# Start of a hybrid encoder layer: the filter network's chain and the order of the first loads and TensorE blocks are rearranged

## What was changed

Angles are formed in turns: the first operation on a product scales it and adds a start that was made once, a rounded copy is taken off, and the sine's own scale turns it back; the three subtractions of parts of pi and the clamp go. The phases of the sine tables are made on VectorE instead of GpSimd, whose iotas come first. The first load is split, with the last layer's weights in a part of its own. x is loaded before the second condition chunk, and the fourth condition chunk is loaded in two halves, each waited for by itself. On TensorE all `mlp` products come ahead of the condition chunks; `ada(0)` stands between the two halves of the filters, `ada(1)` between the two groups of spectra, and `xT3` after `ada(3)`. ScalarE copies out the spectra before it normalises x. Banks, and the order in which they are emptied, follow.

```diff
@@ banks and order @@
-    jobs += [(f"spectrum0{j}", "act") for j in SPECTRUM_ORDER]
-    jobs += [("xT0", "act"), ("xT1", "dve"), ("xT2", "act"), ("xT3", "dve")]
-    jobs += [("ada0", "act"), ("ada1", "act"), ("ada2", "dve"), ("ada3", "dve")]
+    jobs += [(f"spectrum{o}{j}", "act") for o in range(2) for j in SPECTRUM_ORDER]
+    jobs += [("xT0", "act"), ("xT1", "dve"), ("xT2", "act")]
+    jobs += [("ada0", "act"), ("ada1", "act"), ("ada2", "dve"), ("ada3", "dve"), ("xT3", "dve")]
     jobs += [(f"modcol{i}", "dve") for i in range(4)]
-    jobs += [(f"spectrum1{j}", "act") for j in SPECTRUM_ORDER]
-START_BANKS = [0, 1, 2] + [3, 0, 1, 2, 3, 0, 1, 2] + [3, 0, 1, 2] + [3, 0, 1, 2] + [4, 5, 6, 7] * 3
+START_BANKS = [0, 1, 2] + [3, 0, 1, 2] * 4 + [3, 0, 1] + [4, 5, 6, 7] + [2] + [4, 5, 6, 7]
-    EVICTIONS.insert(EVICTIONS.index("spectrum12"), _name)
+    EVICTIONS.insert(EVICTIONS.index("cg0"), _name)
@@ SyncE @@
-            sp.dma_start(filter_net, a["filter_net"]).then_inc(mlp_landed, 16)
+            sp.dma_start(filter_net[:, NET_Z:], a["filter_net"][:, NET_Z:]).then_inc(mlp_landed, 16)
             sp.dma_start(vec[:, :, :], a["columns"].rearrange("p (i j) -> p i j", j=P)).then_inc(vec_landed, 16)
+            sp.dma_start(filter_net[:, 0:NET_Z], a["filter_net"][:, 0:NET_Z]).then_inc(w4_landed, 16)
...
+            sp.dma_start(x[:, :, :], a["x"][0].rearrange("(t p) m -> p t m", p=P)).then_inc(x_landed, 16)
             load_chunk(1)
-            sp.dma_start(x[:, :, :], a["x"][0].rearrange("(t p) m -> p t m", p=P)).then_inc(x_landed, 16)
-            for n in range(2, NF):
+            load_chunk(2)
+            sp.dma_start(slot_view("ada", 3)[:, 0, :], a["w_ada"][0, 6 * P:7 * P, 0:2 * D])\
+                .then_inc(half_ada_landed, 16)
+            sp.dma_start(slot_view("ada", 3)[:, 1, :], a["w_ada"][0, 7 * P:8 * P, 0:2 * D])\
+                .then_inc(slot_landed[3], 16)
+            for n in range(4, NF):
                 load_chunk(n)
@@ GpSimd @@
+            pool.iota(position_row, pattern=[[1, 2], [2, P]], base=0, channel_multiplier=0,
+                      allow_small_or_imprecise_dtypes=True).then_inc(positions_made, 1)
...
+            pool.memset(quarter_turn, math.pi / 2).then_inc(positions_made, 1)
+            step(pool.memset(ones[:, :], 1.0))
             step(pool.memset(ident[:, :], 0.0))
...
-            step(pool.tensor_scalar(phase[:, 0:256], position_row, odd_col, 0.5 / n_512, ALU.mult, ALU.mult))
...
-            pool.tensor_tensor(turn_cos, turn_cos, phase, ALU.subtract).then_inc(phase_made, 1)
...
-            pool.wait_ge(modcol_ready, 1)
             mix_kernel(0)
+            pool.wait_ge(products_ready, JOB["xT3"] + 1)
             mix_kernel(1)
@@ TensorE @@
-            pe.wait_ge(consts_made, 1)
-            pe.wait_ge(mlp_landed, 16)
...
+            pe.wait_ge(mlp_landed, 16)
             mlp(0)
             mlp(1)
-            ada(0)
             mlp(2)
-            ada(1)
             pe.wait_ge(sin_done, 3)
-            pe.wait_ge(w4_summed, 1)
             for s in range(2):
+                if s:
+                    ada(0)
+                pe.wait_ge(w4_summed, s + 1)
                 for t in range(TT):
                     for o in range(2):
...
+            spectrum(0)
+            ada(1)
+            spectrum(1)
             ada(2)
-            spectrum(0)
...
+            pe.wait_ge(consts_made, 1)
             pe.wait_ge(xn_ready, TT)
-            for i in range(4):
+            for i in range(3):
                 turn_x(i)
             ada(3)
+            turn_x(3)
...
-            spectrum(1)
@@ ScalarE @@
-                act.activation(mlp_y[:, 3, :], mlp_y[:, 0, :], ACT.Sin).then_inc(sin_done, 1)
+                act.activation(mlp_y[:, 3, :], mlp_y[:, 2, :], ACT.Sin, scale=-2 * 3.1415925).then_inc(sin_done, 1)
...
             root(1, x_rt, x_ms)
+            spectrum_out(0)
             act.wait_ge(r_ready, 1)
             act.wait_ge(x_squared, TT)
             for t in range(TT):
                 act.activation(x_n[:, t, :], x[:, t, :], ACT.Copy, scale=x_r[:, t:t + 1]).then_inc(xn_ready, 1)
-            spectrum_out(0)
+            act.wait_ge(kernel_mixed, 4)
+            spectrum_out(1)
             copy_out("ada0", part[:, 0, :])
...
-            act.wait_ge(kernel_mixed, 4)
-            spectrum_out(1)
@@ VectorE @@
+            dve.wait_ge(positions_made, 5)
+            step(dve.tensor_scalar(phase[:, 0:256], position_row, odd_col, 0.5 / n_512, ALU.mult, ALU.mult))
+            step(dve.tensor_scalar(phase[:, 256:384], odd_row, even_col, 0.5 / n_512, ALU.mult, ALU.mult))
+            step.wait()
+            step(dve.tensor_scalar(turn_sin, phase, ROUND, None, ALU.add))
+            step(dve.tensor_scalar(turn_cos, phase, 0.25, ROUND, ALU.add, ALU.add))
+            step.wait()
+            for turn in (turn_sin, turn_cos):
+                dve.scalar_tensor_tensor(turn, turn, -ROUND, phase, ALU.add, ALU.subtract).then_inc(phase_made, 1)
             dve.wait_ge(mlp_landed, 16)
+            step(dve.tensor_scalar(turn_rate, hf_col[:, 3:4], 1.0 / (2 * math.pi), None, ALU.mult))
+            step.wait()
+            step(dve.tensor_scalar(turn_start, hf_col[:, 0:3], turn_rate, None, ALU.mult))
+            step.wait()
...
-                emptied_here(dve.tensor_scalar(y, b[:, 0:SEQ], hf_col[:, n:n + 1], hf_col[:, 3:4],
-                                               ALU.add, ALU.mult))
+                emptied_here(dve.tensor_scalar(turns, b[:, 0:SEQ], turn_rate, turn_start[:, n:n + 1],
+                                               ALU.mult, ALU.add))
                 emptied_here.wait()
-                step(dve.tensor_scalar(turns, y, 1.0 / (2 * math.pi), ROUND, ALU.mult, ALU.add))
-                step.wait()
-                step(dve.tensor_scalar(turns, turns, -ROUND, None, ALU.add))
-                for part_of_pi in (PI_A, PI_B, PI_C):
-                    step.wait()
-                    step(dve.scalar_tensor_tensor(y, turns, -part_of_pi, y, ALU.mult, ALU.add))
-                step.wait()
-                dve.tensor_scalar(y, y, 3.1415925, -3.1415925, ALU.min, ALU.max).then_inc(sin_asked, 1)
+                step(dve.tensor_scalar(rounded, turns, ROUND, None, ALU.add))
+                step.wait()
+                dve.scalar_tensor_tensor(beyond, rounded, -ROUND, turns, ALU.add, ALU.subtract)\
+                    .then_inc(sin_asked, 1)
...
             windowed(0, 0)
             windowed(0, 1)
+            windowed(1, 0)
+            windowed(1, 1)
             dve.wait_ge(x_squared, TT)
...
-            windowed(1, 0)
-            inverse_root(1, x_ms, x_rt, x_r, x_t)
-            dve.sem_inc(r_ready, 1)
-            windowed(1, 1)
...
             dve.tensor_tensor(taps, taps, hy_bias, ALU.add).then_inc(tap_biased, 1)
+            inverse_root(1, x_ms, x_rt, x_r, x_t)
+            dve.sem_inc(r_ready, 1)
```

More of the change, by code:

```diff
@@ L348, in build_layer @@
         lam_s = small[:, 42:48]
+        turn_rate, turn_start = small[:, 48:49], small[:, 49:52]
         s_max = small[:, 52:68].rearrange("p (h c t) -> p h c t", c=2, t=TT)
@@ L401, in build_layer @@
         phase_made = sem("phase_made")
+        positions_made = sem("positions_made")
+        w4_landed = sem("w4_landed")
+        half_ada_landed = sem("half_ada_landed")
         tables_made = sem("tables_made")
@@ L708, in _ @@
             step = Steps(pool, pool_step)
+            pool.iota(position_row, pattern=[[1, 2], [2, P]], base=0, channel_multiplier=0,
+                      allow_small_or_imprecise_dtypes=True).then_inc(positions_made, 1)
+            pool.iota(odd_row, pattern=[[2, P]], base=1, channel_multiplier=0,
+                      allow_small_or_imprecise_dtypes=True).then_inc(positions_made, 1)
+            pool.iota(odd_col, pattern=[[1, 1]], base=1, channel_multiplier=2,
+                      allow_small_or_imprecise_dtypes=True).then_inc(positions_made, 1)
+            pool.iota(even_col, pattern=[[1, 1]], base=0, channel_multiplier=2,
+                      allow_small_or_imprecise_dtypes=True).then_inc(positions_made, 1)
+            pool.memset(quarter_turn, math.pi / 2).then_inc(positions_made, 1)
+            step(pool.memset(ones[:, :], 1.0))
             step(pool.memset(ident[:, :], 0.0))
@@ L719, in _ @@
                            allow_small_or_imprecise_dtypes=True))
-            step(pool.memset(ones[:, :], 1.0))
             step(pool.memset(pos[:, :, :], FAR))
@@ L724, in _ @@
             pool.memset(mean_col, 1.0 / 32).then_inc(consts_made, 1)
[L726 to L734, removed]
-            step.wait()
-            step(pool.memset(quarter_turn, math.pi / 2))
-            step(pool.tensor_scalar(phase[:, 0:256], position_row, odd_col, 0.5 / n_512, ALU.mult, ALU.mult))
-            step(pool.tensor_scalar(phase[:, 256:384], odd_row, even_col, 0.5 / n_512, ALU.mult, ALU.mult))
-            step.wait()
```

(48 more changed lines are left out.)

## What the kernel has to compute

```python
# modulation: c -> 6 vectors of 1024 (w_ada is 1024 x 6144)
mod = silu(c) @ w_ada + b_ada
h = rmsnorm(x, norm1_g) * (1.0 + sc1) + sh1          # x is 256 x 1024
proj = h @ w_in + b_in

# Hyena filters: a small network over 256 positions, hidden width 64
z = concatenate([t, cos(ang), -sin(ang)])            # 33 features
hdn = sin(freq * (z @ w1 + b1))
hdn = sin(freq * (hdn @ w2 + b2))
hdn = sin(freq * (hdn @ w3 + b3))
filt = (hdn @ w4).reshape(seq, 2, 2, 512) * window

# long convolution, twice, through spectra of length 512
kern = concatenate([h_fwd[:1] + h_bwd[:1], h_fwd[1:], 0, h_bwd[:0:-1]])
z = xg * (irfft(rfft(z) * rfft(kern)) + d_bias * z)
```

## The kernel as it stood

| | before |
|---|---|
| median of 3 runs | 1280.24 us (1279.20 to 1280.74) |
| profiled execution, its own time | 1281.19 us |
| profiled execution, span | 1279.3 us |
| TensorE matmul busy | 1213.1 us (95%) |
| VectorE busy | 408.1 us (32%) |
| ScalarE busy | 200.4 us (16%) |
| GpSimd busy | 33.2 us (3%) |
| HBM read | 473.70 MB, 371 GB/s over the span |
| share of the chain that ended last | PE 65%, DMA 31% |
| TensorE busy in the first of 40 slices (32 us each) | 5 tenths, then 9 |
| DMA busy by slice | 9, 9, 5, 3, 4, 4, 3, 8, 7, 9, 5, then 9 |

### Its profile

One profiled execution on the slowest core, in us unless ns is written; L12 is line 12 of the kernel. 1 busy time (PEld: TensorE's weight loads), 2 busy tenths in 40 slices (PEclk: granted clock), 3 DMA queues, 4 the chain that ended last, 5 costly groups with the idle time before them and its releaser, 6 DMA issues.

```text
span 1279.3 us, 14060 instructions
## 1 busy us (share of the span) xinstructions
PE 1213.1 (95%) x5542; PEld 581.3 (45%) x5542; DVE 408.1 (32%) x781; ACT 200.4 (16%) x402; POOL 33.2 (3%) x50
## 2 busy tenths in 40 slices
PE   5999999999999999999999898999999999999897
PEld 1787478887644343333333333343333333333332
DVE  5178896794312211131021112121210211121213
ACT  3222004230221010011111001110201110011000
POOL 3300100010000000000000000000000000000000
PEclk9999999999999999999999999999999999999999
DMA  9953443879599999999999999999999999999995
GB/s 376 379 184 135 137 166 108 328 297 401 226 384 401 427 423 428 430 428 427 428 426 429 430 429 426 427 430 427 428 426 430 428 425 430 428 429 426 427 424 218
DMA packets 52643, 475.22 MB, mean 371 GB/s; under 512 B 3985, under 2 KB 4145, under 8 KB 23938
## 3 DMA queue, kind: packets, MB, share of 16 engines
q1 hardware_dynamic: 51474, 471.26, 88.7%
q0 software_dynamic: 1136, 3.51, 0.8%
HBM read 473.70 MB, written 1.05 MB: 371 GB/s over the span
## 4 chain that ended last, share of the span: by engine, by line
PE 65%; DMA 31%; DVE 1%; issue 1%; SPq 1%; ACT 1%; DVEq 0%
DMA ring_sb<-w_down 22%; PE bank L1184 16%; PE bank L1283 13%; PE bank L887 12%; DMA area_3h_sb<-w_down 9%; PE bank L1139 4%; PE bank L1299 3%; PE bank L1042 3%; PE bank L896 3%; PE bank L1083 2%; PE bank L1153 1%; PE bank L1239 1%; PE bank L826 1%; PE bank L1261 1%; SPq L624 0%
## 5 line engine op out<-in xcount | busy, mean ns | idle before, releaser
L1184 PE MATMUL bank<-ring_sb,area_sb 128*64 128x512 f32 x1280 | 345.2, 598 | 5.1 <-DMA ring_sb<-w_gu 4.9
L1283 PE MATMUL bank<-ring_sb,area_sb 128*64 128x512 f32 x752 | 227.3, 604 | 20.7 <-DMA ring_sb<-w_down 8.2
L1184 PEld LDWEIGHTS bank<-ring_sb,area_sb 128*64 128x64 f32 x1280 | 107.5, 137 | 179.4 <-issue 177.5
L1184 PE MATMUL bank<-area_sb 128*64 128x512 f32 x640 | 174.3, 600 | 9.7 <-DMA ring_sb<-w_gu 9.7
L887 PE MATMUL bank<-area_3h_sb,ring_sb 128*128 128x256 f32 x704 | 154.4, 379 | 0.0
L887 PEld LDWEIGHTS bank<-area_3h_sb,ring_sb 128*128 128x128 f32 x704 | 133.1, 190 | 20.0 <-issue 1.8
L1283 PEld LDWEIGHTS bank<-ring_sb,area_sb 128*64 128x64 f32 x752 | 68.1, 138 | 121.1 <-issue 113.2
L2183 DVE TENSOR_SCALAR area_sb<-bank 128x512 f32<-128x512 f32 x32 | 22.1, 692 | 276.0 <-PE bank L1184 276.0
L1184 PEld LDWEIGHTS bank<-area_sb 128*64 128x64 f32 x640 | 54.1, 138 | 117.7 <-issue 117.7
L2207 DVE TENSOR_TENSOR area_sb<-area_sb,bank 128x512 f32<-128x512 f32 x64 | 44.0, 688 | 172.6 <-PE bank L1299 172.6
L2214 DVE TENSOR_TENSOR area_sb<-bank,area_sb 128x512 f32<-128x512 f32 x32 | 22.1, 692 | 236.1 <-PE bank L1283 221.1
(11 more groups left out here) (283 smaller groups left out, 857.0 us busy)
## 6 DMA issues: line engine op xcount, KB each, us to landing
ring_sb<-w_gu SPq DMA_DIRECT2D x80, 2048.0 KB, 27.0
ring_sb<-w_down SPq DMA_DIRECT2D x47, 2048.0 KB, 24.7
area_sb<-w_gu SPq DMA_DIRECT2D x40, 2048.0 KB, 35.6
ring_sb<-w_in SPq DMA_DIRECT2D x14, 2048.0 KB, 10.3
ring_sb<-w_ada SPq DMA_DIRECT2D x12, 2048.0 KB, 10.6
area_3h_sb<-w_gu SPq DMA_DIRECT2D x8, 2048.0 KB, 36.3
area_sb<-w_down SPq DMA_DIRECT2D x8, 2048.0 KB, 35.6
area_3h_sb<-w_down SPq DMA_DIRECT2D x7, 2048.0 KB, 37.5
```

Of the source, the lines that this page charges most:

```text
L1184: ins = pe.matmul(bank[n][r, :], xT[:, k, r], w[e][:, n * 512:(n + 1) * 512], start=False, stop=k == KT - 1, skip_group_check=True)
L1283: ins = pe.matmul(bank[4 + n][r, :], hidT[:, k, e * SLOTS:(e + 1) * SLOTS], w[e][:, kk // 2, kk % 2, n * 512:(n + 1) * 512], start=False, ...
```

## On the chip

New time over old: 1.0021, so close to no change.

| | before | after |
|---|---|---|
| median of 11 runs | 1280.65 us (1279.09 to 1282.24) | 1283.86 us (1280.86 to 1285.82) |
| ratio, 95% interval | | 1.0021 (1.0013 to 1.0028) |
| profiled execution, its own time | 1281.19 us | 1281.35 us |
| profiled execution, span | 1279.3 us | 1279.6 us |
| GpSimd busy | 33.2 us | 25.3 us |

The change made the kernel 0.21% slower, where 4.7 us less was forecast. The profiled execution after is one of the quickest of its eleven (the median is 2.5 us higher), so its trace shows why nothing was gained, but not where the 3 us went.

What follows compares the result with a forecast made beforehand. Loads were taken to bound the front: the projection's chunk lands at 36.3 us, so it starts near 36.4 us, 5.0 us earlier, less 0.3 us for late activations: 1280.2 - 4.7 = 1275.5 us, range 1273.0 to 1278.2 us.

Steps and rivals of the forecast that it cites:

- The gain passes to the end: From the first large projection, at 41.40 us, TensorE works nearly without a gap, so time gained ahead reaches the end almost whole.
- The filters start earlier: Shorter angle reductions, a smaller first load and two matmul blocks fewer start the filters near 13 us instead of 20.97 us.
- Then the loads bind: Ahead of the projection, second spectra vanish into condition-chunk waits; the fourth chunk, landing at 30.9 us, sets the pace.
- the projection's own chunk: Load of 2.1 MB for the input projection, forecast to land at 36.3 us, later than the 35.1 us chain.
- The 3.44 us of spectra subtracted from the way to the projection: Between the old condition block's end and the projection, moving the second spectra cuts 6.1 us to 2.7 us.
- The turn of x: One transpose of x after the fourth condition block, counted as about 0.5 us on the way to the projection.
- The strongest way to the other side: Slow early TensorE matmuls and ScalarE's longer chain cost 8 us beyond slack: 1283 us; slower by over 0.2% had 0.03.

## Looking back

### Why the prediction was wrong

The prediction was 1275.5 us, and the kernel took 1283.86 us against 1280.65 us before. The main cause of the measured outcome has two parts. The change moved the second group of spectra out of a place where TensorE had little else to do and into a stretch where TensorE itself was the bound, which used up what the shorter filter chain had gained: the projection started at 41.30 us, 41.40 us before. With these spectra alone put back to their old place, the kernel took 1277.14 us. And the empty place that they left, 2.9 us ahead of the input projection, lets TensorE's granted clock fall to half in some executions: with that gap filled and nothing else altered, the changed kernel took 1281.26 us instead of 1283.62 us.

**The gain passes to the end: held.** The prediction said that what is gained ahead of the projection reaches the end almost whole. With the second spectra alone put back, the projection started at 38.90 us, 2.5 us earlier than in the kernel before, and the time fell by 0.27% (0.18 to 0.36%), 3.5 us.

**The filters start earlier: held.** About 13 us was forecast, 13.00 us was measured (20.97 us before).

**"Then the loads bind": this step failed.** The prediction let the second spectra vanish in waits for condition chunks, and took the landing of the fourth chunk, 30.9 us, as the bound, with half a block behind it, so that the fourth block would end at 31.9 us. It ended at 35.73 us. The prediction did not add up TensorE's own work ahead of it. From the first spectra at 21.36 us that is 3.67 (spectra), 1.85 (condition), 3.63 (spectra), 1.85 (condition), 1.46 (turns of x) and 1.90 us (condition), 14.4 us without a gap. Before, the same block ended at 35.3 us. The balance: the first spectra came 6.64 us earlier, and 1.85, 3.63 and 1.85 us of blocks were put behind them that had stood elsewhere, 7.33 us, less 0.29 us for one turn of x fewer. The landing was forecast 0.8 us too early: with the second spectra put back, TensorE reached the fourth chunk at 30.83 us, and its second half released the weight load at 31.71 us. There the block took 1.99 us instead of 1.90 us, so the landing cost 0.1 us at most, and the projection's own chunk, forecast as the last bound at 36.3 us, was not waited for at 38.90 us.

**The 3.44 us of spectra subtracted from the way to the projection: this step failed too.** From the end of the fourth block to the projection the prediction had 3.2 us (0.5 us for a turn of x, and 6.1 us less 3.44 us); it was 5.57 us. Before, the spectra lay ahead of the projection from 37.97 to 41.40 us, but its first inputs were made only at 39.72 us. In the changed kernel the projection starts 0.14 us after the same inputs, so without the spectra it could have started at about 39.9 us before (an estimate from these rows): they held it up for some 1.5 us, not 3.44 us. Taking them away left idle time for the rest. Another 0.94 us was a new cost: VectorE's last operation on the modulation took 1.11 us instead of 0.17 us, because GpSimd's second mixing now ran beside it. With the mixing held back alone the operation took 0.17 us again. The turn of x (0.5 us in the sum) cost nothing, as it ran while ScalarE copied out the block. The Trainium skill, "SBUF — State Buffer", section "SBUF: two separate sides", says that such a VectorE operation with two SBUF inputs and a GpSimd operation that reads SBUF exclude each other for a whole instruction; the trace agrees, since one mixing operation takes 1.24 us (4.95 us for four), and VectorE's operation ends at 40.10 us, where the third of them ends (estimated at 36.36 us and three times 1.24 us).

**The strongest way to the other side: half right.** It named TensorE that runs its small matmuls slowly after being idle early on, and a longer chain on ScalarE. The early part was there: the first eight filter matmuls, from 13.00 us, took 3.42 us, and the second eight, of the same form, 2.00 us; how much of that reached the projection was not tried. A wait of the turns of x for banks does not show. What it did not name is the gap ahead of the projection. In a second trace of the changed kernel the granted clock was 0.50 from 42 to 44 us, the 1.2 GHz level, after 2.9 us idle, and the projection's first 224 matmuls took 50.22 us instead of 48.60 us. Another 0.87 us went to the first condition block, which began at 16.32 us and took 2.72 us instead of 1.85 us. The filters had started 0.46 us earlier and taken 0.36 us more, so the projection began 0.78 us later (42.08 us against 41.30 us). At the block after 125 us that execution, close to the median, was 2.4 us behind the first trace of the same kernel (128.12 us against 125.71 us) and 2.6 us behind the kernel before (125.56 us): most of the 3.2 us between the medians. With three needless products in the gap, and nothing else altered, the median was 1281.26 us against 1283.62 us for the changed kernel on the same chip, and level with before (ratio 0.9997, 0.9987 to 1.0006). The Trainium skill, "TensorE: Matmul & The Clock Gate", section "What's actually happening", says that the array's default state is the throttled one and that activity lifts it. The second trace and the one with the gap filled agree, with the granted clock at 0.50 after the gap and at 1.00 where it was filled.

**What stays open.** The first trace of the changed kernel has the same 2.9 us gap at a granted clock of 1.00, and so has that of the kernel with the loads put back, so the fall is not certain in each execution: two traces with a gap ahead of the projection show it and two do not. In how many executions it comes was not measured. With GpSimd's mixing held back the median was 1280.69 us, some 3 us less than the changed kernel, where 1.1 us was expected. The shorter gap, 1.9 us, may let the clock fall less often, but that kernel's one trace has the fall, so this is argued and not shown. The same holds for the spectra put back: that kernel was 0.48% or 6.1 us faster than the changed one, of which the first traces show 2.4 us ahead of the projection; that the rest comes from the gap being closed fits, but was not separated. That the first condition block is slower in some executions was seen, and neither its cause nor its cost was tried by itself.

### What to carry to other kernels

A block of work ahead of a critical one costs only the time by which it outlasts the making of the critical one's inputs: before moving it, ask what the engine will do in its place, and whether the place that it goes to is bound by the same engine. When a landing is taken as the bound, add up the engine's own blocks from the last fixed point to there first. A gap ahead of a long run of matmuls can cost more than itself, as the one of 2.9 us did here, and a profile that happens to miss it does not clear it; compare its time with the median.

### What the runs showed of the hardware that was not expected

- A gap of TensorE of 1.9 us (ahead of the projection, with GpSimd's mixing held back) and one of 2.9 us (the changed kernel's second trace) were followed by a granted clock of 0.50 from 42 to 44 us, and a wait of 4.0 us for the second condition chunk (the kernel before with only the loads as changed) by one of 0.50 from 22 to 24 us; in two other traces a gap of 2.9 us was followed by 1.00. Filling the gap with needless products was worth 2.4 us in 1284.
- At the very start the rows give a granted clock of 1.00 while the matmuls are slow: in the kernel before, the four matmuls of a filter-network product on 64x256 elements take 1.11 us at 12.29 us and 0.65 us at 16.86 us. In the changed kernel eight filter matmuls take 3.42 us from 13.00 us and eight more 2.00 us from 18.20 us. The granted clock in the rows does not show this first stretch.
- An operation of VectorE on 128x8 elements took 1.11 us instead of 0.17 us beside GpSimd's mixing.
